# Sliding-window attention: 64-query by 192-key scores with the mask inside the contraction

### What is the reference?

```python
delta = qi + WINDOW - kj                              # query pos - key pos
valid = (delta >= 0) & (delta < WINDOW) & (blk * WINDOW + kj - WINDOW >= 0)  # (nb, W, 2W)
scores = jnp.where(valid[None, :, None, None], scores, -jnp.inf)
...
m = jnp.maximum(jnp.max(scores, axis=-1, keepdims=True), sink)
p = jnp.exp(scores - m)
probs = (p / (jnp.sum(p, axis=-1, keepdims=True) + jnp.exp(sink - m))).astype(v.dtype)
out = jnp.einsum('bnhgqk,bnkhd->bnqhgd', probs, vb)
```

### What was edited?

Scores are now made for 64 queries at a time: two query heads side by side are the 128 output rows, against the 192 keys that their window can reach. The contraction has all 128 rows: 64 of the head, and 64 in which the query tile holds a one-hot of the query's position in its block and the key tile holds the mask's additive band (0 or -30000), so that the mask comes out of the same product and the identity matmul is gone. A unit thus has 4 score matmuls of 192 columns in place of 8 of 256. Keys are stored three times, once for each place that a 64-key block can have in a window. The one-hot and band rows, and the zero columns of the probabilities, are written once per half by `fills`. The probabilities keep 256 columns, 64 of them zero; the value products of a unit are still 8 of 128 columns, but consecutive ones write different halves of the output partitions. Rotated queries and keys go to a temporary tile and are copied by VectorE to their places. The head order of the branch weights and of the sinks is changed on the host accordingly. The arena grows from 206000 to 212832 bytes, and all that is left over goes to the pool of float32 temporaries. A DMA no longer passes on that its issuing engine's earlier instructions are done.

```diff
             self.dma_cnt[dma] = self.dma_cnt.get(dma, 0) + 1
             op.dcnt = self.dma_cnt[dma]
-            c2[("eng", eng)] = max(c2.get(("eng", eng), 0), op.seq - 1)
...
+    consts[:, C_HOT:C_HOT + 64] = (r_i[:, None] == c_i[None, :])
+    consts[:, C_BAND:C_BAND + 64] = np.where(c_i[None, :] <= r_i[:, None], -30000.0, 0.0)
+    consts[:, C_BAND + 128:C_BAND + 192] = np.where(c_i[None, :] > r_i[:, None], -30000.0, 0.0)
...
-SBN = 206000
+SBN = 212832
...
-    amb = fixed([256], BF16)
+    khist = fixed([128], BF16)
+    hotb = fixed([64], BF16)
+    bandb = fixed([192], BF16)
...
-    PT = [fixed([1024], BF16, mergedT.off + 8192 + r * 2048) for r in range(4)]
+    PT = [fixed([8, 128], BF16, mergedT.off + 8192 + r * 2048) for r in range(4)]
...
-    qT = fixed([4, HT], BF16, XS0)
+    qa = [fixed([2, 16, 2, 64], BF16, XS0 + r * 8192) for r in range(2)]
+    KA = [[fixed([3648], BF16, XN[i].off + r * 7296) for r in range(2)] for i in range(2)]
...
-            cp("pool", kT[:, 0:128], kT[:, HT:HT + 128])
+            put_k(khist[:, 0:128], 0, 2)
             cp("pool", V[:, 0, :], V[:, 8, :])
+
+        ka = KA[(H + 1) % 2]
+
+        def fills():
+
+            for r in range(2):
+                o = qa[r].all().re(lambda a: a.rearrange("p a b g t -> p (a b g) t"))
+                i = hotb.all().re(lambda a: a.rearrange("p (b t) -> p b t", b=1).to_broadcast([128, 64, 64]))
+                vec("dve", o, 4096, lambda o=o, i=i: nc.vector.tensor_copy(out=o.ap, in_=i.ap), [i], 2.0)
+                o = ka[r].all().re(lambda a: a.rearrange("p (b t) -> p b t", b=19))
+                i = bandb.all().re(lambda a: a.rearrange("p (b t) -> p b t", b=1).to_broadcast([128, 19, 192]))
+                vec("dve", o, 3648, lambda o=o, i=i: nc.vector.tensor_copy(out=o.ap, in_=i.ap), [i], 2.0)
+            for t in PU:
+                mset(t[:, 0:2, 192:256], 0.0, "pool")
+                mset(t[:, 2:4, 0:64], 0.0, "pool")
+
+        def put_k(src, b0, nb):
+
+            for r in range(2):
+                rows = slice(r * 64, r * 64 + 64)
+                o = ka[r][rows, b0 * 192:(b0 + nb) * 192].re(lambda a: a.rearrange("p (b r t) -> p b r t", r=3, t=64))
+                i = Ref(src.tile, rows, src.fk, lambda a: a.rearrange("p (b r t) -> p b r t", r=1, t=64).to_broadcast([64, nb, 3, 64]))
+                vec("dve", o, nb * 192, lambda o=o, i=i: nc.vector.tensor_copy(out=o.ap, in_=i.ap), [i], 2.0)
 
...
-            rope(w3(W["q"], 0, 8, 512), j, b, qT[:, j, b * NB:(b + 1) * NB])
+            qt = bft()
+            rope(w3(W["q"], 0, 8, 512), j, b, qt.all())
+            for k in range(2):
+                rows = slice(k * 64, k * 64 + 64)
+                cp("dve", qa[k][rows, j // 2, b * 8:(b + 1) * 8, j % 2, :], qt[rows].re(lambda a: a.rearrange("p (b t) -> p b t", t=64)))
 
         def k_unit(b):
-            rope(w3(W["kv"], 0, 8, 256), 0, b, kT[:, 128 + b * NB:128 + (b + 1) * NB])
+            kt = bft()
+            rope(w3(W["kv"], 0, 8, 256), 0, b, kt.all())
+            put_k(kt[:, 0:512], 2 + b * 8, 8)
+            if b == 1:
+                cp("dve", khist.all(), kt[:, 384:512])
 
...
         def att_a(t):
+
             n, hh = divmod(t, 2)
             lone = first and n == 0
-            nkb = 1 if lone else 2
-            nk = nkb * 128
-            k0 = 128 if lone else n * 128
-            sc = bank((1024,))
-            parts = []
-            pr = slice(hh * 64, hh * 64 + 64)
-            for g in range(4):
-                parts.append(mmp(sc[:, g * nk:(g + 1) * nk], qT[pr, g, n * 128:(n + 1) * 128], kT[pr, k0:k0 + nk], True, False))
-                parts.append(mmp(sc[:, g * nk:(g + 1) * nk], identb.all(), amb[:, 256 - nk:256], False, True))
-            pe(parts, [nk] * 8, reserve=2)
-            s3 = sc[:, 0:4 * nk].re(lambda a: a.rearrange("p (g k) -> p g k", g=4))
+            nks = (64, 128) if lone else (192, 192)
+            los = (128, 128) if lone else (0, 64)
             A = lambda lo, hi: ast[:, t % 6, lo:hi]
-            vec("dve", A(0, 4), 4 * nk, lambda: nc.vector.tensor_reduce(out=A(0, 4).ap, in_=s3.ap, axis=AX.X, op=ALU.max), [s3])
+            scs = []
+            for e in range(2):
+                i, nk = n * 2 + e, nks[e]
+                nr = nk // 64
+                sc = bank((2, nk))
+                scs.append(sc)
+                k0 = i * 192 + (3 - nr) * 256
+                kv = ka[hh][:, k0:k0 + nr * 256].re(lambda a, nr=nr: a.rearrange("p (r c) -> p r c", r=nr)[:, :, 0:64])
+                pe([mmp(sc[:, p, :], qa[hh][:, p, i, :, :].re(lambda a: a.rearrange("p g t -> p (g t)")), kv, True, True) for p in range(2)],
+                   [nk] * 2, reserve=1)
+                vec("dve", A(2 * e, 2 * e + 2), 2 * nk, lambda e=e, sc=sc: nc.vector.tensor_reduce(
+                    out=A(2 * e, 2 * e + 2).ap, in_=sc.all().ap, axis=AX.X, op=ALU.max), [sc.all()])
             stt(A(4, 8), A(0, 4), -0.125, nsinks[l][:, hh * 4:hh * 4 + 4], ALU.mult, ALU.min)
             tt(A(12, 16), A(4, 8), sm[:, SM_SINK + hh * 4:SM_SINK + hh * 4 + 4], ALU.add)
             pu = PU[t % 4]
-            for g in range(4):
-                act(pu[:, g, 0:nk], sc[:, g * nk:(g + 1) * nk], AF.Exp, bias=A(4 + g, 5 + g), scale=0.125, accum=A(8 + g, 9 + g))
+            for e in range(2):
+                for p in range(2):
+                    g = e * 2 + p
+                    act(pu[:, g, los[e]:los[e] + nks[e]], scs[e][:, p, :], AF.Exp, bias=A(4 + g, 5 + g), scale=0.125, accum=A(8 + g, 9 + g))
             act(A(16, 20), A(12, 16), AF.Exp)
             tt(A(20, 24), A(8, 12), A(16, 20), ALU.add)
             vec("dve", A(24, 28), 32, lambda: nc.vector.reciprocal(out=A(24, 28).ap, in_=A(20, 24).ap), [A(20, 24)])
             for g in range(4):
-                ts(pu[:, g, 0:nk], pu[:, g, 0:nk], A(24 + g, 25 + g), ALU.mult, rate=4.0)
-            att[t] = (n, hh, lone, nkb, nk)
+                x = pu[:, g, los[g // 2]:los[g // 2] + nks[g // 2]]
+                ts(x, x, A(24 + g, 25 + g), ALU.mult, rate=4.0)
+            att[t] = (n, hh, lone)
 
         def att_b(t):
-            n, hh, lone, nkb, nk = att[t]
+
+            n, hh, lone = att[t]
             pu = PU[t % 4]
-            p = bank((1024,), BF16)
-            pe([trp(p[:, (g * nkb + kb) * 128:(g * nkb + kb + 1) * 128], pu[:, g, kb * 128:(kb + 1) * 128])
-                for g in range(4) for kb in range(nkb)], [128] * (4 * nkb), reserve=0)
-            acopy(PT[t % 4][:, 0:4 * nk], p[:, 0:4 * nk])
+            p = bank((8, 128), BF16)
+            todo = [(g, kb) for g in range(4) for kb in range(1 if lone else 0, 2)]
+            pe([trp(p[:, 2 * g + kb, :], pu[:, g, kb * 128:kb * 128 + 128]) for g, kb in todo], [128] * len(todo), reserve=0)
+            pt = PT[t % 4]
+            if lone:
+                for g in range(4):
+                    acopy(pt[:, 2 * g + 1, :], p[:, 2 * g + 1, :])
+            else:
+                acopy(pt.all(), p.all())
 
         def att_c(t):
-            n, hh, lone, nkb, nk = att[t]
+            n, hh, lone = att[t]
             pt = PT[t % 4]
-            o = bank((2, 128))
+            hs = slice(hh * 64, hh * 64 + 64)
+            o = bank((2, 2, 64))
             parts = []
-            for pr in range(2):
-                for gi in range(2):
-                    g = pr * 2 + gi
-                    for kb in range(nkb):
-                        vt = 1 if lone else n + kb
-                        parts.append(mmp(o[gi * 64:gi * 64 + 64, pr, :], V[:, vt, hh * 64:hh * 64 + 64],
-                                         pt[:, (g * nkb + kb) * 128:(g * nkb + kb + 1) * 128], kb == 0, kb == nkb - 1))
+            for e in range(2):
+                for kb in range(1 if lone else 0, 2):
+                    for pr in range(2):
+                        rows = slice(pr * 64, pr * 64 + 64)
+                        parts.append(mmp(o[rows, e, :, :].re(lambda a: a.rearrange("p g t -> p (g t)")),
+                                         V[:, n + kb, hs], pt[:, 2 * (2 * e + pr) + kb, :], lone or kb == 0, kb == 1))
             pe(parts, [128] * len(parts), reserve=0)
-            acopy(yAt[:, hh * 2:hh * 2 + 2, n * 128:(n + 1) * 128], o.all())
+            y = yAt[:, hh * 2:hh * 2 + 2, n * 128:(n + 1) * 128].re(lambda a: a.rearrange("p g (e t) -> p e g t", e=2))
+            acopy(y, o.all())
 
...
-            unit(80, save_hist)
+            unit(78, save_hist)
             q0 += 80
-        unit(T["qkv"] - 0.5, hist)
+        unit(T["qkv"] - 4 if H else 79, fills)
+        unit(q0 - 0.6, hist)
```

More of the change, by code:

```diff
@@ L562 @@
 SM_NMIX, SM_NFFN, SM_SGG, SM_SGB, SM_CVB, SM_CVG, SM_CVLB, SM_SINK, SM_SCW, SM_CVW, SM_N = 0, 8, 16, 20, 24, 28, 32, 36, 44, 56, 180
-C_ID, C_M01, C_AM, C_NF, C_ROT, C_N = 0, 128, 256, 512, 520, 648
+C_ID, C_M01, C_NF, C_ROT, C_HOT, C_BAND, C_N = 0, 128, 256, 264, 392, 456, 648
 FIRST = (0, 3, 1)
@@ L611, in _host_layout @@
         b = inp["w_branch"][l].transpose(1, 0, 2).reshape(4, 128, 4, 8, 128)
```

(25 more changed lines are left out.)

### What does the profiler show before the change?

One profiled execution on the slowest core, in us unless ns is written; L12 is line 12 of the kernel. 1 busy time (PEld: TensorE's weight loads), 2 busy tenths in 40 slices (PEclk: granted clock), 3 DMA queues, 4 the chain that ended last, 5 costly groups with the idle time before them and its releaser, 6 DMA issues.

```text
span 2529.3 us, 35812 instructions; the slowest of 8 cores (2520.4 to 2529.3 us)
## 1 busy us (share of the span) xinstructions
PE 2464.3 (97%) x12322; PEld 1127.8 (45%) x12322; DVE 1427.2 (56%) x2244; ACT 1185.1 (47%) x1970; POOL 450.2 (18%) x488
## 2 busy tenths in 40 slices
PE   5999999999999999999999999999999899999998
PEld 1444444444444444444444444444444344444443
DVE  4167443799647543599927544379955664433112
ACT  2165984411126797422106699541114669823111
POOL 0041234000004223200003223400000322330000
PEclk8999999999999999999999999999999999999999
DMA  7122247533552336734364225743336323373433
GB/s 158 34 51 51 51 101 164 99 71 73 114 121 51 54 60 130 160 74 81 61 150 85 50 51 108 169 91 74 67 69 134 71 51 63 70 156 67 79 58 90
DMA packets 48769, 221.97 MB, mean 88 GB/s; under 512 B 4688, under 2 KB 4944, under 8 KB 37840
## 3 DMA queue, kind: packets, MB, share of 16 engines
q0 software_dynamic: 26496, 163.59, 36.7%
q1 hardware_dynamic: 22096, 56.10, 6.9%
HBM read 366.47 MB, written 16.78 MB: 152 GB/s over the span
## 4 chain that ended last, share of the span: by engine, by line
PE 92%; DMA 3%; ACT 2%; DVE 2%; issue 1%; POOL 0%; SPq 0%; DVEq 0%; ACTq 0%; POOLq 0%
PE psum L782 91%; DMA arena<-x 2%; PE psum L786 1%; DVE arena L850 1%; DMA y<-arena 1%; ACT arena L816 1%; ACT L816 1%; DMA arena<-rope 1%; DVE arena L843 0%; DVE arena L833 0%; ACT arena L822 0%; POOL arena L833 0%; SPq L868 0%; DVEq L156 0%; DVE arena L1050 0%
## 5 line engine op out<-in xcount | busy, mean ns | idle before, releaser
L782 PE MATMUL psum<-arena 128*128 128x512 bf16 (+4 forms) x11826 | 2441.5, 364 | 51.2 <-ACT arena L816 23.5
L782 PEld LDWEIGHTS psum<-arena 128*128 128x128 bf16 (+2 forms) x11826 | 1099.0, 98 | 1373.6 <-issue 129.9
L833 DVE TENSOR_TENSOR arena<-psum,arena 128x512 f32<-128x512 f32 (+1 forms) x576 | 387.5, 687 | 553.8 <-PE psum L782 306.2
L850 DVE SCALAR_TENSOR_TENSOR arena<-arena 128x1024 f32<-128x1024 bf16 (+3 forms) x648 | 615.7, 991 | 53.5 <-ACT arena L816 44.9
L816 ACT ACTIVATE arena<-psum 128x512 bf16<-128x512 f32 (+1 forms) x536 | 311.3, 597 | 655.3 <-PE psum L782 653.2
L816 ACT ACT_TABLE_LOAD x318 | 408.0, 1283 | 64.2 <-PE psum L782 44.2
L833 POOL TENSOR_TENSOR arena<-arena 128x512 bf16<-128x512 f32 (+1 forms) x264 | 329.8, 1256 | 439.6 <-DVE arena L833 403.6
L816 ACT ACTIVATE arena<-arena 128x512 bf16<-128x512 f32 (+3 forms) x356 | 194.7, 576 | 278.9 <-DVE arena L833 236.8
L833 DVE TENSOR_TENSOR arena<-arena,psum 128x512 f32<-128x512 f32 (+1 forms) x160 | 109.0, 686 | 275.3 <-PE psum L782 273.5
L822 ACT COPY arena<-psum 128x1024 bf16<-128x1024 bf16 (+2 forms) x96 | 81.5, 849 | 180.0 <-PE psum L782 122.6
L816 ACT ACTIVATE arena<-psum,arena 128x256 bf16<-128x256 f32 (+3 forms) x284 | 138.4, 489 | 57.4 <-PE psum L782 54.0
(11 more groups left out here) (17 smaller groups left out, 161.4 us busy)
## 6 DMA issues: line engine op xcount, KB each, us to landing
arena<-wgu POOLq DMA_DIRECT2D x44, 1024.0 KB, 8.8
arena<-win POOLq DMA_DIRECT2D x48, 768.0 KB, 7.5
arena<-win POOLq DMA_DIRECT2D x28, 1024.0 KB, 10.5
arena<-wdn POOLq DMA_DIRECT2D x32, 704.0 KB, 6.6
arena<-x SPq DMA_DIRECT2D x24, 512.0 KB, 9.5
arena<-wbr POOLq DMA_DIRECT2D x16, 768.0 KB, 9.8
arena<-wout POOLq DMA_DIRECT2D x8, 1024.0 KB, 13.5
xmid<-arena SPq DMA_DIRECT2D x16, 512.0 KB, 8.9
```

The costliest lines, as they stand in the source:

```text
L782: return ((lambda: nc.tensor.matmul(o.ap, lhsT=l.ap, rhs=r.ap, start=start, stop=stop)), [l, r], [o])
L833: vec(eng, o, nel(a), lambda: eo.tensor_tensor(out=o.ap, in0=a.ap, in1=b.ap, op=op), [a, b], shift=shift)
L850: vec("dve", o, nel(a), lambda: nc.vector.scalar_tensor_tensor(out=o.ap, in0=a.ap, scalar=(sc.ap if isinstance(sc, Ref) else sc), in1=b.ap ...
```

### How fast was the old version?

| | before |
|---|---|
| time, median of 3 runs | 2532.87 us (2530.97 to 2533.39) |
| the profiled execution: its time / its span | 2530.34 us / 2529.3 us |
| TensorE matmul busy | 2464.3 us (97%) |
| VectorE busy | 1427.2 us (56%) |
| ScalarE busy | 1185.1 us (47%) |
| GpSimd busy | 450.2 us (18%) |
| granted TensorE clock, slowest core | 0.990 |

### What was predicted before the run?

The prediction took TensorE to bound the kernel: 2533 us, less 83 us for scores and value products, plus 18 us for VectorE, gives 2468 us, between 2435 and 2505 us.

### Did it help?

The edit saved 2.5% of the run time.

The changed kernel takes 2469.76 us (median of 4 runs, 2467.38 to 2471.14) where the kernel before takes 2533.13 us: a ratio of 0.975, 95% interval 0.9733 to 0.9767, 63.4 us less.

The account below looks back on a forecast made before the run.

Parts of the forecast that it names:

- The main step: Whole kernel: TensorE, busy 97% of the span, bounds it, so TensorE time saved comes off the end unless another engine lags.
- the 18 us charged for VectorE: Start of each half: VectorE's new fills and copies delay emptying of projection banks, stalling TensorE; 18 us added.
- The saving of the scores: Attention units: score matmuls fall from 1.59 us to 0.41 us a unit; 71 us in 60 full units, about 2 in short ones.
- The saving of the value products: Value products in 64 units: alternating column halves bring 0.11 us each toward 0.068 us; 21 us possible, 10 us counted.
- 65 to 130 us of new VectorE work: VectorE's fills and copies over four halves: some 130 us, half of that if copies run twice as fast.
- the fills, put at 67 us: VectorE at the start of each half: 15488 elements at the large bfloat16 product's pace, 16.7 us a half.
- the query copies, put at about 36 us: VectorE at the start of each half: sixteen query copies, about 9 us a half.
- the key copies, put at about 28 us: VectorE at the start of each half: key copies, about 7 us a half.

### Why was the prediction right, and where its terms were off?

The forecast was 2468 us and the time is 2469.76 us. The main step, that TensorE bounds the kernel and that cheaper scores come off the end, is right. That the sum came within 2 us is luck: the scores saved about 10 us more than forecast, the value products saved nothing where 10 us were forecast, and the 18 us charged for VectorE were a guess that came near 22.8 us of added TensorE idle time, only part of which is VectorE's new work.

**The main cause: TensorE's scores became cheap, nearly half of it because two kinds of matmul no longer alternate.** The two kinds are the old score products, with 64 rows of contraction, and the mask products with all 128 rows. TensorE was busy 97% of the span before, and its busy time fell by 84.2 us. From the starts of the instructions in the traces, a full unit's scores cost 1.71 us before: the first 64-row product starts 0.312 us after a 512-column matmul that otherwise passes on after 0.216 us, then seven steps of 0.212 to 0.216 us, then 0.12 us. After, they cost 0.33 us, four steps of 0.082 us with nothing lost going in or out. Sixty units times 1.38 us are 83 us. Two runs split it. With the same 2048 columns but the mask products written first, so that a unit changes kind once, TensorE was busy 40.7 us less and the kernel took 2500.55 us, 32.1 us less than before: nearly half of the TensorE time is the alternation. With the mask product left out altogether TensorE was busy another 19.1 us less (2486.14 us). The last 24.4 us, down to the 2380.1 us of the changed kernel, go with 192 columns for 256 and with a full-height contraction that needs no change of kind on the way in or out; these two were not run apart. The starts split a unit's 1.38 us too: 0.64 us the alternation, 0.43 us the mask's columns (4 times 0.108), 0.20 us the change of kind on the way in and out, 0.11 us the narrower scores (4 times 0.027). By the starts the mask's columns come to 26 us in sixty units, by the busy times to 19.1 us; the split is good to some 6 us.

What a change of kind costs is seen at the weight loads. Where a matmul follows one of its own kind, its weight load starts a whole matmul early: 0.108 us ahead between the 64-row products of 256 columns with the mask written first. At the 505 changes between 64 and 128 rows in the kernel before, it starts about 4 ns ahead of its matmul. In the unit above such a load lasts 0.092 to 0.096 us, near the 0.10 us that a change adds; that the late load is the whole price is not shown.

The Trainium skill says, in "TensorEngine Tiling (Array Packing)", section "Tiling Modes", that a change of the tiling mode drains TensorE. The traces agree that such a change costs time: 0.21 us for each alternating 256-column matmul against 0.109 us for the same product after its own kind.

**The saving of the scores, put at 73 us, was undersized.** The step was right: the new products run at the pace of full-height matmuls (0.082 us each measured, 0.10 us estimated from the transposes). What was off is the size: the prediction took 1.59 us for the old scores from the weight-load row, which leaves out the 0.1 us lost on the way in (1.71 us a unit by the starts), and the new products need 0.33 us, not 0.41 us, because the transposes that they were scaled from start 0.056 us apart, not 0.068 us.

**The saving of the value products, put at 10 us and at most 21 us, does not exist, and it came from a misread row.** The prediction read 16 value products in 1.76 us, 0.11 us each. A line of the timeline merges neighbours of one source line and shows only the first one's shape. The same stretch of weight loads in the kernel before, kept apart by shape:

```profile
L782 PEld LDWEIGHTS psum<-arena 128*128 128x128 bf16 x8 | 0.7, 98 | 0.8
L782 PEld LDWEIGHTS psum<-arena 128*64 128x64 bf16 x8 | 0.3, 109 | 0.4 <-issue 0.4
```

Only eight were value products, in 0.3 us, and they already started in pairs a few nanoseconds apart. Putting the old order of the value products back into the changed kernel gave 2470.88 us, 1.1 us more than without it and within the noise.

**The charge of 18 us for VectorE was near the 22.8 us by which TensorE's idle time grew, but by luck.** The prediction worked out 65 to 130 us of new VectorE work and then charged 18 us without saying how. The work came to about 82 us: the fills, put at 67 us from the pace of a large product of two operands, took 26.0 us (a 4096-element copy took 1.22 us); the query copies, put at about 36 us, took 44.9 us; the key copies, put at about 28 us, took 11.6 us. With the query and key copies cut to one block each, which took 30.7 us off VectorE, the kernel was 16.7 us faster (2453.09 us), and TensorE's idle time fell by 10.7 us. So about half of the idle time that was added is shown to be theirs (by the medians of six cores, 14.7 of 24.7 us); what they cost in full was not measured, since the short copies stayed, and neither was what the fills cost. Three stretches show where: from the first rotated key of the third half to its first product of the next mixer (kernel before 1360 to 1406 us, after 1328 to 1380 us, copies cut 1317 to 1365 us; columns: length, then busy us and count of TensorE, weight loads, VectorE, ScalarE, GpSimd, granted clock, DMA share, GB/s). Before:

```profile
1360.00:1406.00 46.00, 45.27 (x229) 20.74 (x227) 28.24 (x73) 34.88 (x61) 18.66 (x22) 1.00 0.27 50
```

After:

```profile
1328.00:1380.00 52.00, 47.74 (x255) 22.31 (x251) 44.92 (x103) 32.19 (x71) 19.56 (x22) 1.00 0.29 52
```

Copies cut:

```profile
1317.00:1365.00 48.00, 46.89 (x257) 22.29 (x253) 37.33 (x104) 32.51 (x71) 19.51 (x22) 1.00 0.32 58
```

After, VectorE is busy 44.92 of 52 us and TensorE idles 4.3 us; with the copies cut the stretch is 4 us shorter. The stretches hold not quite the same matmuls, so they show the place, and the run gives the size.

**A loss that the prediction did not count:** when TensorE gets faster, part of it comes back as waiting even without any new work. With the mask written first, VectorE had nothing added, and TensorE's idle time still grew by 13.8 us; with the mask left out it grew by 17.6 us. With the copies cut, it stays 12.1 us above the kernel before. There the waits that grew are those put down to ScalarE's copies out of PSUM: they come to 2.4 us in the kernel before, 14.3 us after and 13.5 us with the copies cut. Total wait, count and longest, before and then after:

```profile
PE psum L782 <- ACT arena L822: 2.4, 3, 1.8
```

```profile
PE psum L785 <- ACT arena L825: 14.3, 8, 5.4
```

The longest, 5.4 us from 202.7 us on, ends when ScalarE has done eight other operations first (201.8 to 207.5 us). The second, 4.0 us from 1540.1 us on, comes behind a reload of activations that stands on the chain of after and not on that of before (start, duration):

```profile
1520.73 20.66 DMA arena<-xmid
```

That reload was issued only when a matmul had finished, and ScalarE waited for it; a like reload issued at 356.5 us goes with a wait of 2.6 us. So part of what TensorE saved was held back by work of other engines and by a transfer. With the mask written first these waits stay at 2.4 us and others grow, so the 13.8 us there are not the same waits. No run moves them.

**Rivals that fell.** More float32 slots and the new DMA rule, put into the kernel before, gave 2532.64 us, no change. The 184.8 us fewer table loads on ScalarE cannot be the gain: TensorE's busy time alone fell by 84.2 us, more than the whole gain, and its idle time rose. Whether they kept the idle time from rising further was not tried.

### What carries over to other kernels?

Price a matmul by when the next one starts, and look at what stands next to it: short products of one contraction height interleaved with products of another cost twice their columns here, and grouping them by kind, with no column removed, gave nearly half of the TensorE time that the whole rewrite gave. A mask that rides in unused contraction rows removes both its columns and the change of kind. Before pricing from a merged line of a timeline, split it by shape. Expect part of a saving on the busiest engine to come back as waiting: here 22.8 of 84.2 us.

### What did the runs show of the hardware that was not expected?

VectorE's copies of 512 bfloat16 elements on 64 partitions come in two lengths, and the long one goes with GpSimd. Timelines of VectorE, then of GpSimd, in after (start, duration; a line with x2 merges a short copy and a long one):

```profile
1341.91 1.35 DVE L859 COPY arena<-arena 64x512 bf16<-64x512 bf16 x1
1343.28 1.29 DVE L836 TENSOR_TENSOR arena<-psum,arena 128x512 f32<-128x512 f32 x2
1344.49 1.64 DVE L859 COPY arena<-arena 64x512 bf16<-64x512 bf16 x2
```

```profile
1341.85 1.26 POOL L836 TENSOR_TENSOR arena<-arena 128x512 bf16<-128x512 f32 x1 [1.30 <-DVE arena L836]
1344.71 1.26 POOL L836 TENSOR_TENSOR arena<-arena 128x512 bf16<-128x512 f32 x1 [1.60 <-DVE arena L836]
```

A copy that starts while GpSimd is idle takes 0.27 to 0.29 us. The copy at 1341.91 starts 0.06 us after a GpSimd addition and ends 0.15 us after it: 1.35 us. Of the 64 query copies 27 start during an addition in this way; they take 1.04 to 1.36 us, all end about 0.15 us behind it, and the mean of all is 701 ns. The length of the copy hardly matters: with the copies cut to 64 elements, one takes 0.18 us by itself and 0.93 to 1.16 us behind an addition (8 of 64). The products of VectorE that read PSUM take their 0.69 us throughout.

The Trainium skill says, in "SBUF — State Buffer", section "Who interferes with whom", that VectorE's copies in their two-port modes and GpSimd's instructions exclude each other for a whole instruction, whoever starts first. The trace agrees, for GpSimd being first, with 0.27 us against 1.35 us; the other order, and that these copies run in such a mode, no run here shows. Whether moving the copies to another engine would pay for this reason was not tried.
